# Setup of the gating mixer's constants: ahead of the first FFN, or beside it

### What is the reference?

```python
# layer 0: x += conv_mixer(rmsnorm(x)); x += swiglu(rmsnorm(x))
# layer 1: x += sgu_mixer(rmsnorm(x));  x += swiglu(rmsnorm(x)); final rmsnorm
def _sgu_mixer(h, w_in, b_in, ln_g, ln_b, w_s, b_s, w_out, b_out):
    z = jax.nn.gelu(h @ w_in + b_in, approximate=False)
    u, v = z[..., :D_SGU], z[..., D_SGU:]
    v = _layernorm(v, ln_g, ln_b)
    vc = v.reshape(B, n, c, SGU_HEADS, SGU_HEAD_DIM)
    w = w_s[:, :c, :c] * jnp.tril(jnp.ones((c, c)))
    mixed = jnp.einsum('hts,bnshd->bnthd', w, vc) + jnp.transpose(b_s[:, :c])[:, :, None]
    out = (u * mixed.reshape(B, L, D_SGU)) @ w_out + b_out

def _swiglu(h, w_gate, w_up, w_down):
    return (jax.nn.silu(h @ w_gate) * (h @ w_up)) @ w_down
```

### Which lines change?

The scratch now stays allocated beside FFN 0's own buffers, and FFN 0 waits only for the convolution mixer's buffers (f1). The memsets and the loads are issued ahead of FFN 0 as before, the 16 small loads now each with a record of its own; the VectorE part is a function, `consts_part2`, which the hook calls after the first tile of FFN 0's last slice. The scratch's fence goes to the SGU instead.

```diff
--- before.py
+++ after.py
@@ -699,46 +699,60 @@
         BDB, BDBr = sbC("BDB", [64, 8, 64], BF16)
         BR, BRr = sbC("BR", [KB, 2, D], BF16)
         BRS, BRSr = sbC("BRS", [KB, 8, 64], BF16)
-        with contextlib.ExitStack() as esS:
-            SCR = [(esS.enter_context(nc.sbuf_tensor(f"SCR{i}", [128, D], F32)), Res(f1)) for i in range(3)]
-            SCB = (esS.enter_context(nc.sbuf_tensor("SCB", [128, D], BF16)), Res(f1))
-            if BIAS_K128:
-                op(DVE, lambda: nc.vector.memset(BR[:], 0.0), (), (BRr,))
-                op(DVE, lambda: nc.vector.memset(BRS[:], 0.0), (), (BRSr,))
-            dma(SP, BCG[:], rows_d[1:2, :].broadcast_to([128, D]), (), (BCGr,))
-            dma(SP, BCB[:], rows_d[2:3, :].broadcast_to([128, D]), (), (BCBr,))
-            WMF, WMFr = SCR[2][0][:, :].rearrange("p (h t) -> p h t", h=8), SCR[2][1]
-            dma(SP, WMF, wsT_d[:, :, :], (), (WMFr,))
+        esS = contextlib.ExitStack()
+        esC.enter_context(esS)
+        SCR = [(esS.enter_context(nc.sbuf_tensor(f"SCR{i}", [128, D], F32)), Res(f1)) for i in range(3)]
+        SCB = (esS.enter_context(nc.sbuf_tensor("SCB", [128, D], BF16)), Res(f1))
+        WMF, WMFr = SCR[2][0][:, :].rearrange("p (h t) -> p h t", h=8), SCR[2][1]
+        BDF, BDFr = SCR[0][0][0:64, 0:512].rearrange("p (h t) -> p h t", h=8), SCR[0][1]
+        if BIAS_K128:
+            op(DVE, lambda: nc.vector.memset(BR[:], 0.0), (), (BRr,))
+            op(DVE, lambda: nc.vector.memset(BRS[:], 0.0), (), (BRSr,))
+        op(DVE, lambda: nc.vector.memset(BDF, 0.0), (), (BDFr,))
+        dma(SP, BCG[:], rows_d[1:2, :].broadcast_to([128, D]), (), (BCGr,))
+        dma(SP, BCB[:], rows_d[2:3, :].broadcast_to([128, D]), (), (BCBr,))
+        dma(SP, WMF, wsT_d[:, :, :], (), (WMFr,))
+        bdf_parts = []
+        for b in range(16):
+            rb = Res()
+            rb.w = BDFr.w
+            dma(SP, BDF[4 * b:4 * b + 4, :, 4 * b:4 * b + 4], wsT_d[0:4, :, 0:4], (), (rb,))
+            bdf_parts.append(rb)
+        Fs, Fr = SCR[1][0][0:2, :], SCR[1][1]
+        Hs, Hr = SCB[0][0:2, :], SCB[1]
+        dma(SP, Fs, bs_d[0:1, :].broadcast_to([2, D]), (), (Fr,))
+
+        def consts_part2():
             op(DVE, lambda: nc.vector.tensor_tensor(out=WM[:], in0=WMF,
                                                     in1=TRI[:].unsqueeze(1).broadcast_to([128, 8, 128]), op=ALU.mult),
                (WMFr, TRIr), (WMr,))
-            BDF, BDFr = SCR[0][0][0:64, 0:512].rearrange("p (h t) -> p h t", h=8), SCR[0][1]
-            op(DVE, lambda: nc.vector.memset(BDF, 0.0), (), (BDFr,))
-            for b in range(16):
-                dma(SP, BDF[4 * b:4 * b + 4, :, 4 * b:4 * b + 4], wsT_d[0:4, :, 0:4], (), (BDFr,))
             op(DVE, lambda: nc.vector.tensor_tensor(out=BDB[:], in0=BDF,
                                                     in1=TRI[0:64, 0:64].unsqueeze(1).broadcast_to([64, 8, 64]), op=ALU.mult),
-               (BDFr, TRIr), (BDBr,))
-            for idx, srcrow in ((0, bs_d[0:1, :]), (1, rows_d[0:1, :])):
-                Fs, Fr = SCR[1][0][0:2, :], SCR[1][1]
-                Hs, Hr = SCB[0][0:2, :], SCB[1]
-                dma(SP, Fs, srcrow.broadcast_to([2, D]), (), (Fr,))
-                op(DVE, lambda Fs=Fs, Hs=Hs: nc.vector.tensor_copy(out=Hs, in_=Fs), (Fr,), (Hr,))
-                op(DVE, lambda Fs=Fs, Hs=Hs: nc.vector.tensor_tensor(out=Fs, in0=Fs, in1=Hs, op=ALU.subtract), (Hr,), (Fr,))
-                op(DVE, lambda Fs=Fs, idx=idx: nc.vector.tensor_copy(out=BR[0:2, idx, :], in_=Fs), (Fr,), (BRr,))
-                op(DVE, lambda Hs=Hs, idx=idx: nc.vector.tensor_copy(out=BR[0:1, idx, :], in_=Hs[0:1, :]), (Hr,), (BRr,))
+               tuple(bdf_parts) + (TRIr,), (BDBr, BDFr))
+            for idx, srcrow in ((0, None), (1, rows_d[0:1, :])):
+                if srcrow is not None:
+                    dma(SP, Fs, srcrow.broadcast_to([2, D]), (), (Fr,))
+                op(DVE, lambda: nc.vector.tensor_copy(out=Hs, in_=Fs), (Fr,), (Hr,))
+                op(DVE, lambda: nc.vector.tensor_tensor(out=Fs, in0=Fs, in1=Hs, op=ALU.subtract), (Hr,), (Fr,))
+                op(DVE, lambda idx=idx: nc.vector.tensor_copy(out=BR[0:2, idx, :], in_=Fs), (Fr,), (BRr,))
+                op(DVE, lambda idx=idx: nc.vector.tensor_copy(out=BR[0:1, idx, :], in_=Hs[0:1, :]), (Hr,), (BRr,))
             op(DVE, lambda: nc.vector.tensor_copy(
                 out=BRS[0:2].rearrange("p h (b t) -> p h b t", b=16),
                 in_=BR[0:2, 0, :].rearrange("p (h t) -> p h t", h=8)[:, :, 0:4].unsqueeze(2).broadcast_to([2, 8, 16, 4])),
                (BRr,), (BRSr,))
-            fS = fence([x[1] for x in SCR] + [SCB[1]])
 
         def hook0(i):
+            if i == 0:
+                consts_part2()
             if i == 1:
                 norm_s1(0)
                 norm_s2(0, V_SNG)
 
-        f2 = ffn(0, fmerge(f1, fS), V_FNG0, tile_hook=hook0)
+        f2 = ffn(0, f1, V_FNG0, tile_hook=hook0)
+        fS = fence([x[1] for x in SCR] + [SCB[1]] + bdf_parts)
+        esS.close()
+        f2 = fmerge(f2, fS)
+
 
         with contextlib.ExitStack() as es3:
             def sb3(name, shape, dt):
```

### What did one profiled run look like?

How to read it: one execution, slowest core, us unless ns; L and a number is a source line. 1 busy time by engine, 2 the same in 40 slices (tenths; PEclk the granted TensorE clock), 3 DMA queues, 4 the chain that set the end, 5 groups by cost and what they waited for, 6 DMA issues and landing times.

```text
span 2141.9 us, 27206 instructions; the slowest of 8 cores (2136.6 to 2141.9 us)
## 1 busy us (share of the span) xinstructions
PE 1743.3 (81%) x9298; PEld 831.4 (39%) x9298; DVE 935.0 (44%) x1360; ACT 522.3 (24%) x720; POOL 360.7 (17%) x152
## 2 busy tenths in 40 slices
PE   4697988879544099999999878768699999999863
PEld 4243333333323034444444433333434444444432
DVE  2324446354443242452533555575552533524454
ACT  2233424443322001101011153345211011010221
POOL 0454453544553000000000000000100000000000
PEclk9798998989866599999999999889799999999975
DMA  8523523225253130321321265556841321302012
GB/s 226 87 39 40 79 33 52 35 40 79 42 79 55 30 60 11 50 40 21 60 36 25 40 99 79 77 81 101 118 73 21 60 40 21 58 3 40 1 79 84
DMA packets 100083, 122.67 MB, mean 57 GB/s; under 512 B 2895, under 2 KB 89039, under 8 KB 99921
## 3 DMA queue, kind: packets, MB, share of 16 engines
q0 software_dynamic: 93184, 97.52, 31.1%
q1 hardware_dynamic: 6769, 23.40, 3.7%
HBM read 209.13 MB, written 11.00 MB: 103 GB/s over the span
## 4 chain that ended last, share of the span: by engine, by line
PE 67%; DVE 15%; ACT 7%; issue 6%; DMA 4%; SPq 0%; POOL 0%; DVEq 0%; ACTq 0%; POOLq 0%
PE ps L173 65%; DVE CONV L547 3%; DVE RSTD L248 2%; ACT SQ L383 2%; DMA SCR<-wsT 2%; DVE HT L396 2%; DVE RS L539 1%; DMA xin<-xp 1%; DVE STAT L780 1%; ACT L246 1%; DVE XT L673 1%; DVE V L788 1%; DVE CONV L549 1%; DVE YF L904 1%; ACT L499 1%
## 5 line engine op out<-in xcount | busy, mean ns | idle before, releaser
L173 PE MATMUL ps<-HT,ring 128*128 128x512 bf16 (+1 forms) x5120 | 952.4, 349 | 124.5 <-ACT SG L661 56.1
L173 PEld LDWEIGHTS ps<-HT,ring 128*128 128x128 bf16 x5120 | 440.3, 100 | 629.9 <-issue 163.5
L173 PE MATMUL ps<-HID,ring 128*128 128x512 bf16 (+1 forms) x1760 | 337.4, 347 | 34.3 <-DVE XT L673 22.0
L663 DVE TENSOR_TENSOR HID<-ps,SG 128x512 bf16<-128x512 f32 (+1 forms) x220 | 127.6, 596 | 501.0 <-PE ps L173 497.6
L523 POOL TENSOR_TENSOR DG<-IDB,VEC 128x3968 bf16<-128x3968 bf16 x40 | 274.6, 6874 | 199.5 <-PE ps L173 183.5
L661 ACT ACTIVATE SG<-ps 128x512 f32<-128x512 f32 (+1 forms) x220 | 114.8, 522 | 787.8 <-PE ps L173 787.3
L673 DVE TENSOR_TENSOR XT<-ps,XT 128x512 f32<-128x512 f32 (+1 forms) x480 | 273.4, 595 | 55.7 <-DVE XT L673 37.7
L173 PE MATMUL ps<-GA,DG 128*128 128x512 bf16 x992 | 240.8, 404 | 49.5 <-DVE RS L539 22.1
L173 PEld LDWEIGHTS ps<-HID,ring 128*128 128x128 bf16 x1760 | 150.8, 99 | 219.8 <-issue 67.8
L173 PEld LDWEIGHTS ps<-GA,DG 128*128 128x128 bf16 x992 | 100.4, 102 | 187.0 <-issue 84.2
L248 DVE RECIPROCAL RSTD<-RSTD 128x512 f32<-128x512 f32 (+1 forms) x25 | 69.8, 2792 | 131.0 <-ACT RSTD L246 131.0
(11 more groups left out here) (101 smaller groups left out, 941.3 us busy)
## 6 DMA issues: line engine op xcount, KB each, us to landing
ring<-w_pw POOLq DMA_DIRECT2D x30, 1024.0 KB, 11.7
ring<-w_in POOLq DMA_DIRECT2D x20, 1024.0 KB, 9.2
ring<-w_gate POOLq DMA_DIRECT2D x10, 1024.0 KB, 9.5
ring<-w_up POOLq DMA_DIRECT2D x10, 1024.0 KB, 11.4
ring<-w_down POOLq DMA_DIRECT2D x10, 1024.0 KB, 15.5
ring<-w_out POOLq DMA_DIRECT2D x10, 1024.0 KB, 13.8
xin<-xp SPq DMA_DIRECT2D x16, 512.0 KB
y_p<-OUTTa SPq DMA_DIRECT2D x8, 512.0 KB
```

The costliest lines, as they stand in the source:

```text
L173: fns.append(lambda o=o, l=l, r=r, i=i: nc.tensor.matmul(o, l, r, start=(i == 0), stop=(i == n - 1)))
L663: op(DVE, lambda sg=sg, ub=ub, n=n, j=j, t0=t0: nc.vector.tensor_tensor(out=HID[:, j, t0:t0 + n], in0=ub[:, :n], in1=sg[:, :n], op=ALU.mul ...
```

### What were the times without the change?

| what | value |
|---|---|
| median of 3 runs | 2143.72 us (2142.78 to 2212.67) |
| the profiled execution's own time | 2142.93 us |
| its span, slowest core | 2141.9 us (cores 2136.6 to 2141.9) |
| TensorE (PE) matmul busy | 1743.3 us, 81% of the span |
| VectorE (DVE) busy | 935.0 us, 44% |
| ScalarE (ACT) busy | 522.3 us, 24% |
| one addition of a down product to XT (L673) | mean 595 ns, 480 of them |
| chain that ended last, largest parts | PE 67%, DVE 15%, ACT 7%, issue 6%, DMA 4% |
| of it, DMA SCR<-wsT | 2% |

### What did the forecast say?

Nothing but the setup was taken to bound the kernel around the change, TensorE waiting for banks that ScalarE and VectorE free. Sum: 2143.7 - 50 + 6 + 1 + 2 = about 2102 us, range 2092 to 2112.

### What happened to the run time?

The edit saved 1.8% of the run time.

The changed kernel takes 2106.36 us (median), before 2144.71 us in the same comparison: a ratio of 0.9817 (95% interval 0.9806 to 0.9828), 1.8% less. The forecast was 2102 us. In some executions of either kernel the cores of a die run some per cent longer at a lower granted clock; the medians are of all ten executions, the ratio of those without this.

The account below looks back on a forecast made before the run.

Parts of the forecast that it names:

- The start: At FFN 0's start: ScalarE starts at about 695.8 us instead of 746.3, TensorE resumes near 698, 50 us less.
- The three memsets: Ahead of the first HID product on VectorE: about 2.8 us, mostly under ScalarE's table load and first activations.
- The block in the last slice: VectorE part between two tiles of down products: some 10.2 us in which no bank is freed, 6 us lost.
- the row load within the block: One row load, included in the about 9 us of VectorE work from BDB to the last copies.
- The wait of nearly 1 us for added semaphores: With the moved VectorE part in the last slice: nearly 1 us more lost for the added semaphore waits.
- TensorE fills six banks meanwhile: During the VectorE block: 24 matmuls at 0.22 us, 5.3 us, then TensorE resumes after a first eviction of 0.6 us.
- The clock: In the 1200 to 1260 us stretch, granted 0.94 of the clock: a second pause may cost 2 us more.
- The way to a slower kernel: Constant transfers hold back first slices' weight loads, TensorE at half clock some 120 us, costing 60: about 2163 us; chance 0.02.

### Why was the prediction nearly right?

The main cause is that FFN 0 starts 50.2 us earlier, as ScalarE and VectorE no longer wait there for the scratch of the constants, and that the setup's VectorE block, moved between two down tiles of FFN 0's last slice, gives back 10.2 us, both means over the cores. These 10.2 us are measured on the stretch from the slice's first down product to TensorE's restart behind the norm of tile 0: 31.7 us, before 21.4. With the same operations spread over the slice's gate/up phase the stretch took 21.4 us again and the kernel 0.9775 of before instead of 0.9817.

- The start. The forecast had ScalarE wait only for the convolution mixer's last stores and TensorE resume near 698 us, 50 us earlier. TensorE resumed at 697.10 us on the slowest core, and the wait that went measures 50.2 us. Right. With the 16 small loads side by side as the only change, the first Silu came 18.5 us earlier and the kernel took 2133.07 us beside 2146.65. That is what this part gives alone; no run shows whether the full change needs it.
- The three memsets were put under ScalarE's table load; the first HID product came at 698.22 us, and TensorE had resumed 1.12 us before it. Right.
- The block in the last slice. The forecast summed 10.2 us of VectorE work and a loss of 6 us by TensorE's wait, 1 us by semaphore waits and 2 us by the clock, 9 us in all. It cost 10.2 us in the mean and 11.96 us on the slowest core. In the mean, 8.7 us of it had passed when TensorE restarted behind the block (forecast 6 and 1), and 1.6 us came behind that, by the clock (forecast 2).
- The term that was mis-sized is the row load within the block, which was taken over from a quiet stretch. It took 1.61 us there, and 4.11 us where it went; on the slowest core the block took 12.6 us (1151.66 to 1164.25) instead of 10.2, in the mean of the cores 12.0. With that row loaded ahead, the block took 8.8 us and the stretch was 4.5 us shorter.
- The wait of nearly 1 us for added semaphores, for which the forecast gave no row, was put in the wrong place; its size was near. VectorE steps through eight waits ahead of WM and ten ahead of BDB at about 0.07 us each, but while the last addition and WM still run: BDB starts at 1152.79, no later than WM ends (1152.88). It shows at the SGU's start instead, where ScalarE passes 19 waits, before two: TensorE's pause ahead of the SGU's third group of products (V) is 0.84 us longer, here after and before on core 1.

```profile
1201.84 3.35 PE L173 MATMUL ps<-ring,HT 128*128 128x512 bf16 x8 [2.76 <-DVE STAT L794]
...
1238.68 1.89 PE L173 MATMUL ps<-ring,HT 128*128 128x512 bf16 x8 [1.92 <-DVE STAT L780]
```

- "TensorE fills six banks meanwhile" was wrong in order. It first stood still for 3.48 us on a late signal (the helper places a signal only where one is asked for, and the next one behind tile 0's additions was that of the block's third operation), then filled the banks, then stood again for 4.09 us. With a signal placed on each of tile 0's last additions it filled the banks at once and waited 8.1 to 9.8 us at their end, and the kernel took 0.9835 of before; the end of the block decides.
- The clock was put at 2 us. The 16 products behind the block (eight of tile 1, and the eight with SQ, the sum of squares for the norm) took 5.2 us in the mean of the cores and 6.4 us on the slowest, before 3.6: 1.6 and 2.7 us. The 24 products ahead of them ran slower too (6.66 us on the slowest core, about 5.3 at full speed), but within the block's time: at full speed, with the signals placed, TensorE restarted no earlier behind the block.
- The metric follows the slowest core. The mean span fell by 40.3 us, the median of the slowest core by 38.4 (2144.71 to 2106.36). The forecast's terms come to 41 us, the 2102 us being rounded down from 2102.7; they left out that cores differ. In the profiled execution the slowest core was 2.6 us over the mean before and 6.2 us after. Of these 6.2 us, 1.8 stand in the stretch of the block (31.7 us in the mean, 30.7 to 33.4) and 3.1 behind it, where the eight products shown above, 3.35 us instead of 1.89, are 1.5; the rest is open.
- The way to a slower kernel, constant transfers holding up the weight loads, didn't come about: from TensorE's restart to the last slice core 1 took 447.37 us before and 446.71 us after.

So the mechanism of both main terms held and the sizes came near. Within the block luck helped: VectorE waited some 2 us longer for the row load than was put down (3.3 us in the mean, before 1.3), but the wait of 5.5 us (10.2 - 5.3 + 0.6) had been rounded up to 6 and given 1 us of semaphore waits that came elsewhere.

### What carries over to other kernels?

A setup that is taken out of a fence isn't free where it lands: look for the stretch in which the engine that does it waits for the others in every round (here VectorE in gate/up, 2.76 us a pair), not the one in which it alone frees the banks. Hand it out in pieces shorter than that wait, and issue every load of it ahead. Take a load's duration from the stretch that it moves to, not from the one that it leaves.

### What did the runs show of the hardware?

An 8 KB load amid a weight load. Its idle cost to VectorE was 1.3 to 1.5 us on the eight cores before and 2.6 to 3.9 us after. The DMA views of the two stretches, after (core 1, 1150 to 1165 us; queues with packets, MB, share of 16 engines):

```profile
q0 software_dynamic: 1646, 1.65, 76.2%
q1 hardware_dynamic: 4, 0.01, 0.2%
```

and before (core 4, 735 to 745 us):

```profile
q1 hardware_dynamic: 44, 0.02, 0.8%
```

In narrower windows of the same view, the load's four packets lie in 1159.7 to 1160.5 us after and in 741.0 to 741.9 us before; from the load's issue (1156.31 and 740.13) to 1159.7 and to 741.0 there is none. So the packets began over 3 us after the issue instead of about 0.9, while the engines carried weights; the longer time is a wait ahead of them. The Trainium skill's page "DMA: Bandwidth & Descriptors", section "Queues, rings and completion order", says that each DMA engine takes turns between its queues packet by packet; 4.11 against 1.61 us agrees with a small load that has to take its turn, though no run here separates that from other causes, or shows that turns by packet make a wait of this length.

The clock behind a pause. In the last slice eight 512-column products took 3.57 us behind pauses of 4.09 or 9.78 us and 1.89 us where the last pause was 0.30 us, near the two levels of 1.2 and 2.4 GHz. The granted clock of these eight and the eight of SQ was 0.56 behind the pause of 4.09 us and 1.00 behind that of 0.30 us, in the windows view:

```profile
1165.11:1171.47 6.36, 6.36 (x16) 2.16 (x16) 4.02 (x7) 0.00 (x0) 0.00 (x0) 0.56 0.01 3
...
1165.58:1169.20 3.62, 3.61 (x16) 1.46 (x16) 3.62 (x7) 0.00 (x0) 0.00 (x0) 1.00 0.02 5
```

The Trainium skill's page "TensorE: Matmul & The Clock Gate", section "What's actually happening", describes a clock that falls to half when the array idles; these rows agree. Where the slow time falls decides what it costs. On core 4, the fastest after, it lay on the 24 products ahead of the block's end, and the eight behind it ran at full speed:

```profile
1153.89 8.27 PE L173 MATMUL ps<-HID,ring 128*128 128x512 bf16 x24 [3.44 <-DVE SCB L735]
...
1164.68 1.89 PE L173 MATMUL ps<-HID,ring 128*128 128x512 bf16 x8 [2.52 <-DVE XT L673]
```

Its stretch took 30.7 us, core 1's 33.4, with blocks of the same 12.6 us.
